# Expert rows of a hybrid layer gathered and stored as 4 KB halves over 128 partitions

**Profiler page.** The page is one execution under the profiler, slowest core; times in us unless marked ns, Lnnn a source line. Parts: engine busy times, 40 slices in busy tenths (PEclk is TensorE's granted clock), DMA queues, the critical chain, the costliest instruction groups (busy, mean ns, idle before and its releaser), DMA issues.

```text
span 2546.4 us, 31377 instructions
## 1 busy us (share of the span) xinstructions
PE 2345.7 (92%) x11118; PEld 1853.3 (73%) x11118; DVE 1550.4 (61%) x1753; ACT 1223.4 (48%) x1398; POOL 281.1 (11%) x171
## 2 busy tenths in 40 slices
PE   8999999899999999999997599999989999999981
PEld 8888688667889998887886466666666666666650
DVE  4232576554335543226344588888888888888875
ACT  5121333453323442225242377676667776677661
POOL 0000000000000000000000113222222222222220
PEclk9999999999999999999999699999999999999995
DMA  5333133103325564232224399999999999999985
GB/s 196 92 97 99 42 99 94 55 25 135 115 92 155 174 182 132 92 97 82 89 82 165 127 390 406 408 396 406 395 394 401 405 398 399 402 402 399 407 352 220
DMA packets 137006, 579.27 MB, mean 227 GB/s; under 512 B 18104, under 2 KB 20336, under 8 KB 82416
## 3 DMA queue, kind: packets, MB, share of 16 engines
q1 hardware_dynamic: 131824, 561.67, 59.2%
q0 software_dynamic: 5120, 16.79, 2.0%
HBM read 570.01 MB, written 25.17 MB: 234 GB/s over the span
## 4 chain that ended last, share of the span: by engine, by line
PE 61%; DMA 17%; DVE 12%; issue 6%; ACT 4%; DVEq 0%; SPq 0%; ACTq 0%; POOL 0%; POOLq 0%
PE psd L725 37%; DMA e_raw<-in_w_gate_dram 9%; DMA e_raw<-in_w_down_dram 7%; DVE e_lo L2050 5%; PE psx L1114 3%; PE psd L1142 3%; PE psx L1115 3%; ACT e_hi L1519 2%; DVE y_sb L2173 1%; PE psx L1099 1%; PE psd L1017 1%; PE psd L1019 1%; PE psd L1018 1%; PE psx L1033 1%; PE psx L1034 1%
## 5 line engine op out<-in xcount | busy, mean ns | idle before, releaser
L2050 DVE TENSOR_TENSOR e_lo<-e_raw,e_hi 128x2048 fp32r<-128x2048 f32 x320 | 720.6, 2285 | 140.0 <-ACT e_hi L1519 138.9
L1519 ACT ACTIVATE e_hi<-e_raw 128x2048 fp32r<-128x2048 f32 x320 | 602.2, 1912 | 89.2 <-DMA e_raw<-in_w_gate_dram 65.7
L1629 DVE TENSOR_TENSOR w_lo<-w_raw,w_hi 128x1024 fp32r<-128x1024 f32 (+1 forms) x240 | 291.0, 1213 | 553.8 <-ACT w_hi L1192 553.7
L1192 ACT ACTIVATE w_hi<-w_raw 128x1024 fp32r<-128x1024 f32 (+1 forms) x240 | 252.0, 1050 | 681.3 <-PE psd L725 643.4
L1114 PE MATMUL psx<-e_hi,xt_pair 128*128 128x512 f32 x1024 | 429.5, 419 | 67.4 <-DVE e_lo L2050 61.6
L1115 PE MATMUL psx<-e_lo,xt_pair 128*128 128x512 f32 x1024 | 417.1, 407 | 0.0
L1114 PEld LDWEIGHTS psx<-e_hi,xt_pair 128*128 128x128 f32 x1024 | 203.3, 198 | 141.9 <-DVE e_lo L2050 94.7
L663 POOL DMA_INDIRECT y_rows<-y_sb,put_idx x32 | 208.1, 6504 | 593.5 <-DVE y_sb L2173 593.5
L1142 PE MATMUL psd<-e_raw,he 128*128 128x512 f32 x512 | 234.4, 601 | 3.6 <-DVE y_sb L2173 3.6
L1115 PEld LDWEIGHTS psx<-e_lo,xt_pair 128*128 128x128 f32 x1024 | 203.2, 198 | 41.0
L725 PE MATMUL psd<-act_hi,w_hi 128*128 128x512 f32 x576 | 224.2, 389 | 0.0
(11 more groups left out here) (326 smaller groups left out, 3239.1 us busy)
## 6 DMA issues: line engine op xcount, KB each, us to landing
e_raw<-in_w_gate_dram SPq DMA_DIRECT2D x128, 1024.0 KB, 11.6
e_raw<-in_w_up_dram SPq DMA_DIRECT2D x128, 1024.0 KB, 7.8
e_raw<-in_w_down_dram SPq DMA_DIRECT2D x128, 1024.0 KB, 10.1
w_raw<-in_w_in_dram SPq DMA_DIRECT2D x72, 512.0 KB, 3.6
w_raw<-in_w_ckv_dram SPq DMA_DIRECT2D x64, 512.0 KB, 3.7
w_raw<-in_w_out_dram SPq DMA_DIRECT2D x32, 512.0 KB, 3.6
w_raw<-in_w_cq_dram SPq DMA_DIRECT2D x32, 512.0 KB, 3.6
w_raw<-in_w_co_dram SPq DMA_DIRECT2D x32, 512.0 KB, 3.7
```

The costliest lines, as they stand in the source:

```text
L1192: act.activation(w_hi[j % 2][:, :, 0:w], w_raw[j % 4][:, :, 0:w], ACT.Copy).then_inc(hi_done, 1)
L1519: act.activation(e_hi[n][:, :], raw_at(b, r)[:, :], ACT.Copy).then_inc(e_hi_done, 1)
L1629: dve.tensor_tensor(w_lo[j % 2][:, :, 0:w], w_raw[j % 4][:, :, 0:w], w_hi[j % 2][:, :, 0:w].bitcast(F32), ALU.subtract).then_inc(lo_done, 1)
L2050: dve.tensor_tensor(e_lo[n][:, :], raw_at(b, r)[:, :], e_hi[n][:, :].bitcast(F32), ALU.subtract).then_inc(e_lo_done, 1)
```

**Old kernel.**

| | us |
|---|---|
| median of 3 runs | 2550.5 |
| lowest and highest | 2547.7, 2553.53 |
| span of the profiled execution, first to last instruction | 2546.4 |

**Reference program.**

```
expert_id, gates = ...            # two experts per token, two weights
def expert_block(args):
    tok, e = args                 # the tokens of one block, and its expert
    xb = x_pad[tok]               # rows gathered by token
    a = jax.nn.silu(xb @ w_gate[e]) * (xb @ w_up[e])
    return a @ w_down[e]
y_rows = y_rows * row_w           # the gate of each row
y = segment_sum(y_rows, row_tok)  # a token's two rows are added
out = rmsnorm(x + y)
```

**Modification.** Both DRAM tensors are seen as rows of 4 KB, two for each token: `h_rows` has 1024 rows and `y_rows` 2048. `xg` and `y_sb` become tiles of 128 partitions x 1024 columns. Partition s holds the first half of slot s's row, partition 64 + s the second half. The indirect DMAs use 128 row numbers, so the slots' table holds doubled numbers: VectorE writes 2 n in the lower half of the partitions, ScalarE 2 n + 1 in the upper half. GpSimd waits for both halves of the table before its first `take`.

`turn_rows` then needs 8 transposes of 128 x 128 in place of 16 of 64 x 64, since one transpose turns a piece of both halves. The k-th gives the features k, k + 8, ... of the first half of the row and of the second. So that the weights' rows match, the pieces of gate and up are cut in another order: pieces 0 and 1 come from the rows 0 to 1023, pieces 2 and 3 from the rest, and partition p holds eight rows of each half. A run stays 8 KB for a partition. The copies out of PSUM write the same elements to other places. `y_sb`'s first two pieces of 512 columns stay in the lower 64 partitions, the last two go to the upper 64, so there ScalarE takes the lower half of the sum and VectorE adds the upper one.

```diff
-        xg = at("xg", [BLOCK, D], 96)
-        y_sb = at("y_sb", [BLOCK, D], 104)
+        xg = at("xg", [P, HALF], 96)
+        y_sb = at("y_sb", [P, HALF], 104)
...
-        h_rows = nc.dram_tensor("h_rows", (T, D), F32, kind="Internal").ap()
-        y_rows = nc.dram_tensor("y_rows", (2 * T, D), F32, kind="Internal").ap()
+        h_rows = nc.dram_tensor("h_rows", (2 * T, HALF), F32, kind="Internal").ap()
+        y_rows = nc.dram_tensor("y_rows", (4 * T, HALF), F32, kind="Internal").ap()
...
+        def turned_rows(k):
+            return psx[2 + k][:, :].rearrange("p (k h s) -> p k h s", k=4, h=2)
+        def pair_half(k, s0):
+            return xt_pair[:, :, :].rearrange("p (h k) s -> p k h s", h=2)[:, 4 * k:4 * k + 4, :, s0:s0 + BLOCK]
+        def y_part(m):
+            half = m // 2
+            rows_ = slice(BLOCK * half, BLOCK * half + BLOCK)
+            other = slice(BLOCK - BLOCK * half, P - BLOCK * half)
+            return rows_, other, y_sb[rows_, 512 * (m % 2):512 * (m % 2) + 512]
...
-                    src = w[past:][one_e].rearrange("e (p k) f -> p (e k) f", k=KT)[:, 4 * q:4 * q + 4, :]
+                    src = w[past:][one_e].rearrange("e (h p k) f -> p (e h) k f", h=2, p=P)[:, q // 2, 4 * (q % 2):4 * (q % 2) + 4, :]
...
             pool.wait_ge(slot_made, 2)
+            pool.wait_ge(slot_high, 2)
...
-                pool.tensor_copy(take_idx[:, 0:2], slots[0:BLOCK, col(b), 0:2]...)
+                pool.tensor_copy(take_idx[:, 0:2], slots[:, col(b), 0:2]...)
                 pool.indirect_dma_start(
                     out=xg[:, :], out_offset=None, in_=h_rows[:, :],
                     in_offset=bass.IndirectOffsetOnAxis(ap=take_idx[:, 0:1], axis=0),
-                    bounds_check=T - 1, oob_is_err=False).then_inc(xg_land, 16)
+                    bounds_check=2 * T - 1, oob_is_err=False).then_inc(xg_land, 16)
...
-                for k in range(KT):
-                    ins = pe.transpose(psx[2 + k // 8][:, BLOCK * (k % 8):BLOCK * (k % 8) + BLOCK],
-                                       xg[:, k:D:KT], ident[0:BLOCK, 0:BLOCK])
+                for k in range(KT // 2):
+                    ins = pe.transpose(psx[2 + k // 4][:, P * (k % 4):P * (k % 4) + P], xg[:, k:HALF:KT // 2], ident[:, :])
...
-            act.activation(slots[BLOCK:P, :, 0:2], got[:, :, 0:2], ACT.Copy, bias=float(OUT_OF_RANGE)).then_inc(slot_high, 1)
+            act.activation(slots[BLOCK:P, :, 0:2], got[:, :, 0:2], ACT.Copy, scale=2.0,
+                           bias=float(2 * OUT_OF_RANGE + 1)).then_inc(slot_high, 1)
...
-                    act.activation(y_sb[:, 512 * m:512 * m + 512], psd[m][BLOCK:P, :], ACT.Copy).then_inc(y_low_out, 1)
+                    rows_, other, y_m = y_part(m)
+                    act.activation(y_m, psd[m][other, :], ACT.Copy).then_inc(y_low_out, 1)
...
-            dve.tensor_scalar(slots[0:BLOCK, :, 0:2], got[:, :, 0:2], float(OUT_OF_RANGE), None,
-                              ALU.add).then_inc(slot_made, 1)
+            dve.tensor_scalar(slots[0:BLOCK, :, 0:2], got[:, :, 0:2], 2.0, float(2 * OUT_OF_RANGE),
+                              ALU.mult, ALU.add).then_inc(slot_made, 1)
```

More of the change, by code:

```diff
@@ L46 @@
 BLOCK = 64
+HALF = D // 2
 MAX_MORE = (2 * T - 1) // BLOCK
@@ L200, in layer @@
         fold = small("fold", [P, BLOCK])
-        take_idx = small("take_idx", [BLOCK, 4], I32)
-        put_idx = small("put_idx", [BLOCK, 4], I32)
+        take_idx = small("take_idx", [P, 4], I32)
+        put_idx = small("put_idx", [P, 4], I32)
         tok_f = small("tok_f", [P, TT, 2, 2])
@@ L531, in store_rows @@
                 sp.wait_ge(n_xs, XS_AT["ffn"] + t + 1)
-                sp.dma_start(h_rows[t * P:(t + 1) * P, :], ffn_xs[t % 2][:, :]).then_inc(h_store[t % 2], 16)
+                sp.dma_start(h_rows.rearrange("(t h) d -> t (h d)", h=2)[t * P:(t + 1) * P, :], ffn_xs[t % 2][:, :]).then_inc(h_store[t % 2], 16)
             for t, r in enumerate((0, 1, 2, 3, 4)):
@@ L572, in _ @@
             sp.wait_ge(experts_done, 1)
-            y_of = y_rows.rearrange("(k t p) d -> t p k d", k=2, p=P)
+            y_of = y_rows.rearrange("(k t p h) d -> t p k (h d)", k=2, p=P, h=2)
             sp.dma_start(y_back[0][:, 0, :], y_of[0][:, 0, :]).then_inc(back_land[0], 16)
@@ L648, in take @@
                     pool.wait_ge(xg_turned, b)
-                pool.tensor_copy(take_idx[:, 0:2], slots[0:BLOCK, col(b), 0:2].rearrange("s b c -> s (b c)")).then_inc(take_copied, 1)
+                pool.tensor_copy(take_idx[:, 0:2], slots[:, col(b), 0:2].rearrange("s b c -> s (b c)")).then_inc(take_copied, 1)
                 wait_alone(pool, take_copied, b + 1, slot_made, 2)
@@ L659, in put @@
                     wait_alone(pool, y_store, b * 16, slot_made, 2)
-                pool.tensor_copy(put_idx[:, 0:2], slots[0:BLOCK, col(b), 0:2].rearrange("s b c -> s (b c)")).then_inc(put_copied, 1)
+                pool.tensor_copy(put_idx[:, 0:2], slots[:, col(b), 0:2].rearrange("s b c -> s (b c)")).then_inc(put_copied, 1)
                 pool.wait_ge(put_copied, b + 1)
@@ L665, in put @@
                     in_=y_sb[:, :], in_offset=None,
-                    bounds_check=2 * T - 1, oob_is_err=False).then_inc(y_store, 16)
+                    bounds_check=4 * T - 1, oob_is_err=False).then_inc(y_store, 16)
             pool.wait_ge(xg_zero, 2)
@@ L1543, in rows_out @@
                 for k in range(2):
-                    act.activation(xt_pair[:, 8 * k:8 * k + 8, 0:BLOCK], psx[2 + k][:, :].rearrange("p (k s) -> p k s", k=8),
-                                   ACT.Copy).then_inc(xt_high, 1)
+                    act.activation(pair_half(k, 0), turned_rows(k), ACT.Copy).then_inc(xt_high, 1)
             def gate_up(b, more=False):
@@ L2146, in rows_out @@
                     dve.wait_ge(xt_high, b * 2 + (k + 1))
-                    dve.tensor_tensor(xt_pair[:, 8 * k:8 * k + 8, BLOCK:P],
-                                      psx[2 + k][:, :].rearrange("p (k s) -> p k s", k=8),
-                                      xt_pair[:, 8 * k:8 * k + 8, 0:BLOCK].bitcast(F32), ALU.subtract).then_inc(xg_out, 1)
+                    dve.tensor_tensor(pair_half(k, BLOCK), turned_rows(k), pair_half(k, 0).bitcast(F32),
+                                      ALU.subtract).then_inc(xg_out, 1)
             def up_scaled(b, more=False):
@@ L2171, in y_add @@
                     dve.wait_ge(y_low_out, b * 4 + (m + 1))
-                    y_m = y_sb[:, 512 * m:512 * m + 512]
-                    dve.tensor_tensor(y_m, psd[m][0:BLOCK, :], y_m, ALU.add).then_inc(y_out, 1)
+                    rows_, other, y_m = y_part(m)
+                    dve.tensor_tensor(y_m, psd[m][rows_, :], y_m, ALU.add).then_inc(y_out, 1)
             def expert(b, behind, ahead):
```

**Outcome.** The kernel now needs 1.5% less time.

The changed kernel takes 2512.67 us (median of 4 runs, 2507.06 to 2515.15), the kernel before, timed beside it, 2551.93: a ratio of 0.9848, 95% interval 0.9833 to 0.9863, or 39 us less where 30 were forecast. The profiled execution took 2515.15 us, with a span of 2513.4.

What follows compares the result with a forecast made beforehand. Slow DMA packets around gathers were taken to bound the expert stage; -29.5 + 1.2 - 1.0 - 0.7 = -30.0 us on the 2546.4 span, plus 4.1 kept, gave 2520.5 us, with 8 in 10 from 2502 to 2546.

Steps and rivals of the forecast that it cites:

- Gathers: Expert stage: gathering over 128 partitions saves 1.13 us for each of 29 gathers in the saturated stretch, 32.8 us.
- The tenth taken off: Expert stage: faster DMA meets SyncE's waits for VectorE sooner, so only 29.5 of the gathers' 32.8 us pass on.
- the loop's other terms at 0: Expert loop: shorter transposes, doubled indirect issues, index doubling, PSUM copies and the weights' new order each change nothing, 0 us.
- the rival *more: Expert stage: engines in step halve the 21 us of other losses and no tenth is lost: 2507 us, chance 0.14.
- The 4.1 us between span and median: Whole kernel: median of runs lies 4.1 us over the profiled span; kept, taking 2516.4 to 2520.5 us.
- second step: Gather's DMA: in a 128-partition transfer each engine serves one port, so the whole 1.13 us a gather goes.
- Packets of half the size: Saturated expert stage: twice as many packets for the same 16.8 MB cost +1.2 us, by another stretch +3.6.
- Transposes: Turning rows on TensorE: 8 wide ones take 1.0 us, 1.0 less an expert; hidden in the loop, counted at the start.
- Start: Before the first expert matmul: later index copy, sooner gather data and shorter transposes sum to -1.0 us (-2.1 to +0.5).
- Issues: GpSimd's gather and store issues in the loop: 128 indices may take up to twice 0.96 us, hidden, so 0.
- the slower rival: Expert loop: doubled issues on GpSimd keep VectorE from its port, delaying e_lo, +59 us less 30: 2580 us, chance 0.06.
- End: Last store to first read back: rows alone go faster over 128 partitions, -0.7 us of 4.4.

Runs made afterwards that it cites:

- halves one after the other: Changed kernel with its gather issued as two indirect DMAs, first halves into partitions 0 to 63, then second halves into 64 to 127: 2548.04 us, ratio 0.9987.
- 128 slots, lower half, neighbours: Kernel before with one gather of 128 slots, the upper 64 unfilled, so the same 8 KB rows land in partitions 0 to 31: 2543.69 us, ratio 0.9965.
- 128 slots, lower half, dealt out: Kernel before with a 128-slot gather, upper 64 unfilled, and tokens in every second slot first (partitions 0, 2, ... 62): 2527.81 us, ratio 0.9919.
- 128 slots, each row twice: Kernel before with a 128-slot gather whose upper 64 slots repeat the lower ones' 8 KB rows, moving 8.4 MB more: 2545.09 us, ratio 0.9973.

**Why the forecast held, and where it was off.**

One measure puts the kernels in order: the mean rate in the 24 us behind a gather's issue, over 28 gathers of the stretch, and the loss that it means against 425 GB/s.

```
kernel                              GB/s   loss, us   ratio to before
before                              394.2    1.74     1
two gathers of 4 KB, 64 partitions  393.0    1.81     1.0006
halves one after the other          393.8    1.76     0.9987
128 slots, lower half, neighbours   396.0    1.64     0.9965
128 slots, lower half, dealt out    405.0    1.13     0.9919
128 slots, each row twice           408.8    0.92     0.9973 (with 19.7 us of bytes)
changed                             414.5    0.59     0.9848
before, gathers skipped             414.3    0.60     0.9808
changed, gathers skipped            417.4    0.43     0.9769
```

The last two rows tell how to read the loss: 0.4 to 0.6 us of it is there with no gather at all, so what is left in the changed kernel is hardly the gather's.

**Gathers.** The term was sized 29 x 1.13 = 32.8 us. By the 5 us stretches it is 29 x (1.13 - 0.08) = 30.4, and by the pair of kernels without a gather the excess over the bytes went from 29 us to 1, so by 28. The price and its place were right.

**The tenth taken off, and the loop's other terms at 0.** From the first expert matmul to the last store's issue the time fell by 35.9 us where the terms say 28.3 (29.5 less 1.2), and this is nearly the whole gap between 30 and 39. Two readings of it are left.

By the rates the tenth was the step that failed. The forecast let 29.5 of 32.8 us pass, because a faster DMA would meet the waits of SyncE for VectorE sooner. The stage lost 54 us before and loses 930 x (1 - 416/425) = 20 now: 34 less, which is the gathers' 30.4 and some 4 of the 21 us of other losses. SyncE's waits for `e_lo` take 0.78 of the time in both, here from 1700 to 2280:

```profile
SPq L520 <- DVE e_lo L2067: 450.8, 183, 5.1
```

A long wait of SyncE only tells that its buffers were full when it asked. That this didn't leave the engines short of pieces is what the rate shows.

By the pair without a gather the gathers cost this part 1054.9 - 1001.9 = 53.0 us before and 1019.0 - 995.6 = 23.4 after: 29.6 less, about the term as forecast, and the 6.3 us left over came from what the forecast put at 0 in the loop. The store and the weights' order alone gave none of it; of the transposes the runs show 1 to 3 us, and more of them may show where no gather holds the stage back. Which reading holds, no run decides. The time lies between the forecast and the rival *more*, 2507.

**The 4.1 us between span and median.** All executions with both numbers on record have a time 1.7 to 1.9 us over the span, so the profiled execution of the kernel before took some 2548.2 us, an estimate, and was faster than the median. The 4.1 that the prediction kept is not a fixed cost. The changed kernel's profiled execution was the slowest of its four.

**Cause.** The prediction explained the trough by load: a gather "adds to weights that write the same partitions", and eight ports can't carry both. That falls as it stands. In the two kernels with 128 slots in the lower half the gather adds as much to the same partitions, and the rate stays at 416 and 418 GB/s for the first 8 us. What fits is its second step, that the engines of a 64-slot DMA meet others at a port and those of a 128-slot DMA don't. In the packets' records up to 16 packets of one gather are in flight at once before (mean duration 0.435 us for 8 KB), at most 8 with the same rows in 128 slots (0.31 us). The Trainium skill (DMA: Bandwidth & Descriptors, "The descriptor swizzle") gives for 128 partitions four neighbouring partitions to an engine, each engine to one port; rows in partitions 0 to 31 then sit on eight engines. The count of 8 agrees. That section speaks of transfers of 128 partitions only; the trace shows up to 16 packets, so up to 16 engines, at work on those 32 rows in 64 slots. That these cross the ports of the weights' engines is argued from this, no run shows a port.

The shape alone isn't the whole gain: by the ratios it gave 9 of the 39 us, and 20 with the slots dealt out. What the changed kernel has besides is balance: its halves land in partitions 0 to 31 and 64 to 95, at 4 KB each. By that page's map these are, as an estimate, all 16 engines with 16 KB each, where the lower-half kernels give 32 KB to eight. This fits their slower 8 to 20 us, but is argued and not shown; by the same map every second slot gives each of the eight engines 32 KB again, so it doesn't explain why dealing the slots out gave back some 12 us, and that stays open.

**Packets of half the size.** +1.2 us was taken, +3.6 the other end. A gather's 4 KB packet takes 0.16 us, half of the 0.31 of 8 KB, and the mean is 418 GB/s around it. The gathers' 21 us exceed the 19.7 of their bytes by 1, which fits the term, with several us of noise in the 21.

**Transposes.** 8 wide ones take 1.04 us in the loop, as forecast. At the start, where the granted clock is 0.50, the 1.2 GHz level, 8 take 1.94 us and 16 narrow ones took 2.00: no gain there. The narrow ones take 2.00 us there and 1.97 at full clock, so they don't feel the clock; the wide ones do.

**Start.** -0.9 against -1.0, but by other parts, so the number is luck. There is no gain from the transposes. Behind `slot_val` the gather's issue begins 0.8 us later (8.33 us before, 9.11 now), not 0.4: ScalarE's table is itself 0.3 later than in the trace of before, and the copy of the indices waits for it. From that issue to the first transpose it is 8.27 before and 6.61 now, 1.7 sooner, where up to 1.1 was taken. The issue takes 1.21 us, 0.1 more, not twice as much. (The prediction's own terms give -1.7 as the lower end, not -2.1.)

**Issues.** 1.04 us for 128 indices against 0.96 for 64: +0.08, where up to +1 was left open. So the slower rival, GpSimd holding VectorE, had no ground: VectorE's idle time fell by 31 us. The store's median issue fell from 6.88 to 2.68 us. It goes by the form of the store: with 64 slots beside the new gather the mean is 6.50, with 128 beside the old one 2.56. Why more indices are issued sooner beside VectorE stays open. The work beside the long issue is a `tensor_tensor`, while the box of the Trainium skill that the prediction names (SBUF — State Buffer, 'The "DVE blocks DMA" trap (SWDGE)') speaks of VectorE's 2-port modes: that this lock is what holds the issue is not shown.

**End.** -1.1 against -0.7. Alone, the store's 4 KB packet takes 0.333 x 16 x 2 / 62 = 0.17 us, so 0.34 for 8 KB, as taken; the issue of 0.97 us, against 0.89, took none of it back.

**What to carry to other kernels.**

A DMA share of 1 with a rate under that of the neighbouring stretches means that packets are slow, not that the link is full: compare the rate with and without the suspected transfer before counting bytes. Beside a saturated stream over 128 partitions, an indirect gather should have 128 slots, filled on both sides in one DMA, even if half the rows or bytes would fit into 64; the same data as two DMAs of 64 slots gave 3 us of 39. When a shared limit is lifted, long waits alone are no reason to take something off its price: look for a row that shows the next engine short of time. And compare times from different chips only by their ratios to a kernel that ran on both.

**What the runs showed of the hardware.**

- A gather of some 32 rows of 8 KB in 64 slots costs 49 us in 32 experts beside a saturated weights' stream, one of 64 halves in 128 slots 21, against 19.7 for the bytes. In 64 slots it slows the weights' packets too: 0.45 us for 8 KB while it lands, against 0.32 beside one of 128 slots.
- The shape of an indirect DMA, 64 or 128 slots with the same packets to the same partitions, changes an 8 KB packet from 0.435 to 0.31 us.
- Which of the 128 slots are filled, neighbours or every second one of the lower half, was worth some 12 us (ratios 0.9965 and 0.9919); the edit moves the store's rows too.
- Twice the indices in an indirect DMA cost 0.08 us of issue, and under VectorE's e_lo the store of 128 slots is issued in 2.7 us, the one of 64 in 6.9.
- At a clock of 0.50, 8 transposes of 128 columns take 1.94 us and 16 of 64 columns 2.00; at 1.00 it is 1.04 and 1.97.
